# The order in which a quad's expert weights are requested

### What does this kernel compute?

```python
def moe_ffn(tok, w_router, router_bias, w_gate, w_up, w_down, ...):
    # each token goes to 8 of 64 experts
    def expert_block(args):
        xb, e = args
        return swiglu(xb, w_gate[e], w_up[e], w_down[e])
    ...
def swiglu(x, w_gate, w_up, w_down):
    return (jax.nn.silu(x @ w_gate) * (x @ w_up)) @ w_down
```

### What was edited?

The two loops over the pairs u, one for gate and up and one for down, become one loop: for each pair gate, up and then down are requested, each after the same wait as before.

```diff
--- before.py
+++ after.py
@@ -426,7 +426,6 @@
                     sp.sem_inc(S("sp_starts"), 1)
                     for h in range(2):
                         load_gu(u, h, e[2 * u + h])
-                for u in range(2):
                     sp.wait_ge(S(f"dn_mm{l}"), sp.snap(end + u, min_val=1, max_val=P + 1) if u else end)
                     sp.sem_inc(S("sp_starts"), 1)
                     for h in range(2):
```

### What did one profiled run look like?

The page is one execution under the profiler, slowest core; times in us unless marked ns, Lnnn a source line. Parts: engine busy times, 40 slices in busy tenths (PEclk is TensorE's granted clock), DMA queues, the critical chain, the costliest instruction groups (busy, mean ns, idle before and its releaser), DMA issues.

```text
span 3292.9 us, 36879 instructions
## 1 busy us (share of the span) xinstructions
PE 2568.7 (78%) x11661; PEld 1142.1 (35%) x11662; DVE 1222.9 (37%) x3076; ACT 555.6 (17%) x908; POOL 472.9 (14%) x392
## 2 busy tenths in 40 slices
PE   7889999989999999998655730277779999966663
PEld 1444444544333333333211330264343333322221
DVE  1223332423333333333224899871242323311113
ACT  1112322211111111111111330020111111111111
POOL 0000000012122222122110049100001221211110
PEclk9999999999999999999787775688889999988786
DMA  8600001464677799999997410035074799999997
GB/s 315 210 0 0 0 0 49 189 239 86 199 258 250 242 347 316 341 305 347 361 333 303 132 34 0 17 68 153 25 289 135 258 349 311 348 369 367 363 368 262
DMA packets 167981, 702.90 MB, mean 213 GB/s; under 512 B 19062, under 2 KB 43126, under 8 KB 117498
## 3 DMA queue, kind: packets, MB, share of 16 engines
q1 hardware_dynamic: 125456, 546.76, 42.9%
q0 software_dynamic: 42464, 155.34, 18.4%
HBM read 594.99 MB, written 102.86 MB: 212 GB/s over the span
## 4 chain that ended last, share of the span: by engine, by line
PE 52%; DMA 22%; DVE 15%; issue 5%; SPq 4%; ACT 1%; DVEq 0%; POOL 0%; POOLq 0%; ACTq 0%
PE ps L692 17%; DMA sb_rows<-scratch_f,sb_idxg 10%; PE ps L677 8%; DMA sb_ring<-w_up 7%; PE ps L240 5%; PE ps L818 3%; PE ps L960 3%; PE ps L831 2%; PE ps L892 2%; PE ps L849 2%; PE ps L930 2%; PE ps L929 2%; DMA sb_ring<-scratch_acc 1%; PE ps L935 1%; SPq L442 1%
## 5 line engine op out<-in xcount | busy, mean ns | idle before, releaser
L692 PE MATMUL ps<-sb_ring,sb_work 128*64 128x512 f32 x3904 | 891.2, 610 | 169.3 <-DMA sb_ring<-w_up 164.2
L692 PEld LDWEIGHTS ps<-sb_ring,sb_work 128*64 128x64 f32 x3904 | 293.5, 141 | 747.4 <-issue 746.2
L677 PE MATMUL ps<-sb_ring,sb_work 128*64 128x512 f32 x1952 | 450.3, 603 | 4.0 <-issue 2.8
L1364 DVE TENSOR_TENSOR sb_work<-sb_work,ps 128x256 f32<-128x256 f32 x122 | 51.3, 421 | 823.6 <-ACT sb_work L1036 823.6
L1736 POOL DMA_INDIRECT sb_rows<-scratch_f,sb_idxg x126 | 123.1, 977 | 1275.3 <-DVE sb_gateg L1325 1255.6
L1741 POOL DMA_INDIRECT scratch_acc<-sb_work,sb_idxs x122 | 199.0, 1631 | 168.3 <-DVE sb_work L1351 158.1
L677 PEld LDWEIGHTS ps<-sb_ring,sb_work 128*64 128x64 f32 x1952 | 130.8, 138 | 233.0 <-issue 218.8
L1036 ACT ACTIVATE sb_work<-ps 128x256 f32<-128x256 f32 x122 | 46.7, 383 | 958.2 <-PE ps L692 958.2
L240 PE MATMUL ps<-sb_ident,sb_rows 128*128 128x128 f32 x992 | 144.7, 290 | 63.7 <-DMA sb_rows<-scratch_f,sb_idxg 63.6
L772 PE MATMUL ps<-sb_ring 128*16 128x112 f32 x64 | 14.9, 327 | 209.0 <-DVEq L1578 209.0
L1749 POOL TENSOR_TENSOR sb_work<-sb_work,sb_rows 128x256 f32<-128x256 f32 x10 | 7.6, 761 | 1085.8 <-ACT sb_rows L1002 1085.8
(11 more groups left out here) (364 smaller groups left out, 2837.8 us busy)
## 6 DMA issues: line engine op xcount, KB each, us to landing
sb_ring<-w_gate SPq DMA_DIRECT2D x128, 1024.0 KB, 9.4
sb_ring<-w_up SPq DMA_DIRECT2D x128, 1024.0 KB, 13.6
sb_ring<-w_down SPq DMA_DIRECT2D x128, 1024.0 KB, 12.8
sb_ring<-ada_w SPq DMA_DIRECT2D x12, 2048.0 KB, 9.7
sb_ring<-ada_w POOLq DMA_DIRECT2D x12, 2048.0 KB, 17.0
sb_ring<-scratch_acc SPq DMA_DIRECT2D x30, 512.0 KB, 14.7
sb_rows<-scratch_mod SPq DMA_DIRECT2D x18, 512.0 KB, 9.6
sb_ring<-w_glu SPq DMA_DIRECT2D x4, 2048.0 KB, 21.9
```

The costliest lines, as they stand in the source:

```text
L677: mm = nc.tensor.matmul(PS[h * HB:(h + 1) * HB, 4 + half, :], HHT[u][:, j, h * HB:(h + 1) * HB], dn_rhs(2 * u + h, j, half), start=j == 0, ...
L692: mm = nc.tensor.matmul(PS[h * HB:(h + 1) * HB, 2 + u, :], XT[u][:, j, h * HB:(h + 1) * HB], gu_rhs(2 * u + h, j), start=j == 0, stop=j == ...
```

### What were the times without the change?

| what | value |
|---|---|
| time, median of 3 | 3294.6 us (3289.76 to 3296.71) |
| the profiled execution | 3294.72 us, its span 3292.9 us |
| TensorE (PE) busy | 2568.7 us, 78% |
| gate-up products, L692 | 3904 matmuls, 891.2 us |
| down products, L677 | 1952 matmuls, 450.3 us |
| idle ahead of L692, released by the transfer of w_up | 164.2 us |
| share of the chain that ended last: PE, DMA | 52%, 22% |

### Faster or slower?

The kernel now needs 6.9% more time.

The changed kernel takes 3523.03 us, median of 4 runs (3512.58 to 3528.42), against 3295.65 us for the kernel before in the same comparison. The ratio is 1.0688, 95% interval 1.0665 to 1.0711: 227 us slower. The profiled execution has a span of 3526.6 us, 233.7 us more than before.

A forecast was written before the change was run, and what follows sets the result against it. TensorE was taken to set the end while quads have several bodies, weight transfers where they have one. 18 stalls of 6.5 us (117 us) plus some 5 us at the last quad: 3294.6 + 122, about 3415 us, range 3370 to 3440.

The forecast's parts named there:

- the size of the stall: TensorE's new wait for the second pair's gate and up at a switch: about 6.5 us, 18 times, 117 us.
- 18 of 30 switches: Switches where SyncE's timeline shows the two pairs' gate loads 12 us apart; each was to gain the 6.5 us stall.
- 6 MB would land in 18 to 20 us: Second pair's gate and up behind 2 MB of down weights, leaving at about 1044, land at 1062 to 1063 us.
- 4 MB in 12 us: First pair's gate and up at the 1024 us switch: last issued 1.4 us after 1024.46, landing another 10.2 later.
- The other 12 switches: Switches where the queue is never empty: the new order costs nothing, except some 5 us at the last quad.
- the other side of the forecast: Gathers at switches come sooner, weights land within TensorE's slack; 18 switches give back up to 1 us each, 3280 us; faster 3%.

The follow-up runs named there:

- the kernel with waits of 5 us: Changed kernel with the second pair's gate and up requested as late, but ahead of the first pair's down weights: 3395.93 us, ratio 1.0312 to the kernel before.

### Why was the prediction wrong?

The forecast was 3415 us with a range to 3440, and 3523 was measured. The direction and the mechanism were right; the step that failed is the size of the stall. A body is one pass of TensorE over up to 64 rows for each expert of a quad; a switch is the change from one quad's weights to the next quad's.

- The second pair's gate and up would leave late, behind 2 MB of down weights, in 18 of 30 switches, and TensorE would stall where it did not: so it was. This is the main cause of the 227 us. TensorE waited 12.7 to 13.7 us for w_up, the last of the pair's gate and up transfers, at 17 of these switches, 233.8 us at all 18. With the loads as late but ahead of the down weights the wait was about 5 us and the kernel took 3395.9 us; so 5 us of each wait stay with the late request alone, and the down weights ahead are 8.4.
- 6 MB would land in 18 to 20 us, scaled from 4 MB in 12 us with the same gather and scatter beside them, for a stall of 6.5 us: this is the term that was mis-sized. The landing took 25.5 us and the stall was twice as long, some 13.5 us. The 12 us were read from a stretch in which gathers and scatters moved 0.50 MB; the late load has 2.10 MB of them beside it, two gathers and two scatters, and they took a third of the engines' time. With the scatters left out the landing took 20.5 us and the wait 8.7 us. Also 4 MB alone, as late, took 16.9 us and not 12, beside 1.54 MB of gathers and scatters. A smaller part is on TensorE's side: in the kernel before 13 us lay between the down request and the product that needs these weights, 1.2 of them a wait for a gather, and the forecast kept them. That gather now came in time, and TensorE stood ready after 11.8 us. That the down weights requested behind it cost bandwidth was tested and is not so: held back until gate and up had landed, they left the kernel at 3525.6 us.
- The clock was missing from the sum. After waits of 5 us and of 13 us alike the granted clock stood at 0.50, and the next product took 8.4 to 10.1 us instead of 7.04: the gate-up matmuls took 44.8 us more in all. The trace of before had such rows already, behind the waits of its quads with one body:

```profile
2929.97 9.66 PE L692 MATMUL ps<-sb_ring,sb_work 128*64 128x512 f32 x32 [13.60 <-DMA sb_ring<-w_up]
```

- The other 12 switches would cost nothing but some 5 us at the last quad: near. Eight cycles of one-body quads took 317.7 us against 320.6, with the wait for the weights split in two in most of them, and from the last quad's first request to the end it was 107.9 us against 103.3. What the forecast did not have is that the new stalls take the place of old ones: where the one-body quads begin in each layer TensorE had waited 14 us and now waits 1, 26.4 us less for both, and outside the 18 switches the waits for w_up fell by 24.4 us in sum.
- The gathers did come sooner, as the other side of the forecast had it, but only by 19.9 us.

Put right, the sum is 209.4 us of waits for w_up (233.8 at the 18 switches and 139.8 elsewhere, less the 164.2 of before), 44.8 of slower products and 19.9 back from the gathers: 234.3, and the spans differ by 233.7.

### What carries over to other kernels?

Request transfers in the order in which the consumer needs them, and look at what each request's wait does to those behind it: here the issuing engine stood at a wait for a down product while slots that TensorE needed sooner were already free. When scaling a transfer's time from another stretch, count the bytes of every queue in both stretches, not only one's own, and price indirect ones by their share of the engines. To a stall of some microseconds add what the clock takes from the product behind it, and take off the waits further on that the stall makes shorter.

### What did the runs show that was not expected?

- A wait of 5 us costs as much clock as one of 13: the 32 matmuls of the product behind it took 8.4 to 10.1 us after 17 waits of 4.8 to 5.6 us, and 8.5 to 10.0 us after 17 waits of 12.7 to 13.7. In the kernel with waits of 5 us, the slower products made 38.9 of the 99.6 us that the span grew.
- The scatter and gather queue, GpSimd's, took 15.5% of the engines' time per MB, the weight queue 9.6% (2.10 and 6.78 MB in the same 25.5 us).
- 2 MB queued directly behind a 4 MB load of the same queue did not delay it (16.8 against 16.9 us), and ahead of it they cost 8.4 us.
